# Packed small inputs, w_ada loaded uncast over two queues, an earlier norm for the next chunk, and head norms split into k and q, in an encoder layer on eight cores

### Which function is being tuned?

```python
mod = silu(c) @ w_ada + b_ada                      # split in six: shift, scale, gate, twice
h = rmsnorm(x, norm1_g) * (1 + scale) + shift
z = h @ w_in                                       # u_a, u_g, q, k, v, f
u = u_a * sigmoid(u_g)
q = rmsnorm(q per head, q_norm_g); k = rmsnorm(k per head, k_norm_g)
logf = log_sigmoid(f + b_f)
mix = concat(conv_module(u), attention(q, k, v, cumsum(logf))) @ w_out
x = x + gate1 * mix
x = x + gate2 * ((silu(h2 @ w_gate) * (h2 @ w_up)) @ w_down)    # h2: x, normed and modulated again
```

### What was edited?

- The 15 small inputs become three packed tensors, one DMA each: small_a (c, the bias of the modulation, norm gains, ones), small_b, small_c.
- x tiles 0 to 3 get a buffer of their own (xpre) and are loaded right behind small_a. The first 8 groups of w_ada are loaded as float32, four from ScalarE's queue and four from SyncE's; VectorE casts each to bf16. w_u and w_vf are issued by GpSimd once group 6 is in, w_qk once the last is cast.
- The first chunk's hT is made by 4 wide instructions on ScalarE and 4 on VectorE instead of 16 and 16.
- For later chunks the sums and modulations of tiles 2 and 3 come one step up (`SUM_AT`, `FIN_AT`), and modulations stand ahead of the step's other work on ScalarE and VectorE instead of behind it. The second tile's sum goes to PSUM bank 5 instead of 7.
- k's matmuls precede q's; square, head sum, root and gain are done on k and on q apart, at half the width.
- The forget gate's small operations move ahead of the first gate of u.

```diff
...
     Vaug = z((NT, NH, 65), BF16)
     z = Zone(130560, 179968)
     wa8 = [z((8, 256), BF16) for _ in range(8)]
-    xt3 = z((8, 128), F32)
+    xpre = z((4, 8, 128), F32)
+    z = Zone(13312, 62976)
+    wa32 = [z((8, 256), F32) for _ in range(6)]
...
+    z.at -= 16384
     w_qk, w_vf = z((8, 1024), BF16), z((8, 520), BF16)
...
     def xbuf(t):
-        return xt3 if t == 3 else xring[(t if t < 3 else t - 1) % 3][:, :, 0:rows(t)] if t < 16 else \
-            xring[0].rearrange("p a b -> p (a b)")[:, 0:512].rearrange("p (a b) -> p a b", a=8)
-
-    def xslot(t):
-        return 3 if t == 3 else (t if t < 3 else t - 1) % 3 if t < 16 else 0
+        if t < 4:
+            return xpre[:, t]
+        return xring[(t - 4) % 3] if t < 16 else xring[0].rearrange("p a b -> p (a b)")[:, 0:512].rearrange(
+            "p (a b) -> p a b", a=8)
...
-    SQ_AT, SUM_AT, FIN_AT = (0, 2, 4, 5), (1, 3, 5, 6), (2, 4, 6, 7)
+    SQ_AT, SUM_AT, FIN_AT = (0, 2, 4, 5), (1, 3, 4, 5), (2, 4, 5, 6)
+
+
+    W_ORDER = (0, 1, 2, 4, 3, 5, 6, 7)
...
     def sum_bank(t):
-        return 6 + t % 2 if t < 4 else 4 if t % 4 == 0 else 7
+        return 6 + t % 2 if t < 4 else (4, 5, 7, 7)[t % 4]
...
     def sync_program(e):
-        for t, name in ((cT, "cT"), (b_adaT, "b_adaT"), (n1gT, "n1gT"), (n2gT, "n2gT"), (ones, "ones"),
-                        (triU, "triU"), (triLs, "triLs"), (triUb[0:64], "triUb"), (masks[0:64], "masks"),
-                        (gqk, "gqk_bc"), (conv_wT, "conv_wT"), (conv_bT, "conv_bT"), (ln_gT, "ln_gT"),
-                        (ln_bT, "ln_bT"), (bf_bc, "bf_bc")):
-            e.dma_start(out=t, in_=I[name]).then_inc(*sig("consts", by=16))
-
         def load_x(t):
-            if t >= 4:
-                e.wait_ge(*at("h_lo", t - 4 if t < 7 else t - 3))
-                e.wait_ge(*at("h_hi", t - 4 if t < 7 else t - 3))
-            e.dma_start(out=xbuf(t), in_=I["xt"][t] if t < 16 else I["xst"]).then_inc(*sig(f"x{xslot(t)}", t, by=16))
+            if t >= 7:
+                e.wait_ge(*at("h_lo", t - 3))
+                e.wait_ge(*at("h_hi", t - 3))
+            e.dma_start(out=xbuf(t), in_=I["xt"][t] if t < 16 else I["xst"]).then_inc(
+                *sig(f"xp{t}" if t < 4 else f"x{(t - 4) % 3}", t, by=16))
+
+        e.dma_start(out=small_a, in_=I["small_a"]).then_inc(*sig("consts", by=16))
+        for t in range(4):
+            load_x(t)
+        for g in range(4, 8):
+            e.dma_start(out=wa32[g], in_=I["w_ada"][g]).then_inc(*sig(f"wa{g}", by=16))
+        e.dma_start(out=small_b, in_=I["small_b"]).then_inc(*sig("consts_2", by=16))
+        for t in range(4, 7):
+            load_x(t)
...
-            for c, t in ((None, 4 * j + 7), (0, 4 * j + 8), (1, None), (2, 4 * j + 9), (3, 4 * j + 10)):
+            for c, t in ((None, 4 * j + 7), (None, 4 * j + 8), (0, 4 * j + 9), (1, 4 * j + 10), (2, None), (3, None)):
...
-        for g in range(8):
-            e.dma_start(out=wa8[g], in_=I["w_ada"][g]).then_inc(*sig(f"wa{g}", by=16))
-        e.dma_start(out=identb, in_=I["ident"]).then_inc(*sig("consts_b", by=16))
-        e.dma_start(out=onesb, in_=I["ones"]).then_inc(*sig("consts_b", by=16))
-        e.dma_start(out=maskd, in_=I["maskd"]).then_inc(*sig("consts_b", by=16))
-        for c in range(4):
-            e.dma_start(out=w_u[:, c], in_=I["w_u"][c]).then_inc(*sig(f"w_u{c}", by=16))
-        e.dma_start(out=w_vf, in_=I["w_vf"]).then_inc(*sig("w_vf", by=16))
-        for hh in range(2):
-            e.dma_start(out=w_qk[:, 4 * hh:4 * hh + 4], in_=I["w_qk"][:, 4 * hh:4 * hh + 4]).then_inc(
-                *sig("w_qk", by=16))
-
+        e.dma_start(out=small_c, in_=I["small_c"]).then_inc(*sig("consts_b", by=16))
...
+        for t in range(4):
+            tree(t, sqx, "xsq", "")
+        e.wait_ge(*at("wa6"))
+        for c in range(4):
+            e.dma_start(out=w_u[:, c], in_=I["w_u"][c]).then_inc(*sig(f"w_u{c}", by=16))
+        e.dma_start(out=w_vf, in_=I["w_vf"]).then_inc(*sig("w_vf", by=16))
+        e.wait_ge(*at("wa_cast", 7))
+        for hh in range(2):
+            e.dma_start(out=w_qk[:, 4 * hh:4 * hh + 4], in_=I["w_qk"][:, 4 * hh:4 * hh + 4]).then_inc(
+                *sig("w_qk", by=16))
+        e.wait_ge(*at("consts_2"))
         e.tensor_scalar(out=gqk[:, 0:512], in0=gqk[:, 0:512], scalar1=HD ** -0.5, scalar2=None, op0=ALU.mult).then_inc(
             *sig("pool.gq"))
-        for t in range(4):
-            tree(t, sqx, "xsq", "")
         e.wait_ge(*at("mod", 7))
         e.wait_ge(*at("h_hi", 3))
         e.wait_ge(*at("h_lo", 3))
...
         def head_gain(i):
             R = rows(i)
-            e.wait_ge(*at("qk_act.rstd", i))
-            if i > 0:
-                e.wait_ge(*at("kn", i - 1))
-            e.tensor_tensor(out=Gqk[0:R].rearrange("p (h d) -> p h d", h=16),
-                            in0=gqk[0:R].rearrange("p (h d) -> p h d", h=16),
-                            in1=nst[0:R, 2].unsqueeze(2).to_broadcast([R, 16, HD]), op=ALU.mult).then_inc(
-                *sig("pool.G", i))
+            def gain(qk):
+                e.wait_ge(*at("qk_act.rstd", i, qk))
+                if i > 0:
+                    e.wait_ge(*at(("qn", "kn")[qk], i - 1))
+                elif qk == 1:
+                    e.wait_ge(*at("pool.gq"))
+                e.tensor_tensor(out=Gqk[0:R, 512 * qk:512 * qk + 512].rearrange("p (h d) -> p h d", h=NH),
+                                in0=gqk[0:R, 512 * qk:512 * qk + 512].rearrange("p (h d) -> p h d", h=NH),
+                                in1=nst[0:R, 2, 8 * qk:8 * qk + 8].unsqueeze(2).to_broadcast([R, NH, HD]),
+                                op=ALU.mult).then_inc(*sig("pool.G", i, qk))
+
+            gain(1)
...
     def scalar_program(e):
+        for g in range(4):
+            e.dma_start(out=wa32[g], in_=I["w_ada"][g]).then_inc(*sig(f"wa{g}", by=16))
...
-        for t in range(4):
-            modulate_lo(t, xbuf(t), hT[0][:, :, 128 * t:128 * t + 128], A1, B1, "")
+        e.wait_ge(*at("xr", 3))
+        for k in range(4):
+            e.activation(out=hT[0][:, k].rearrange("p (i t) -> p i t", i=4), in_=xpre[:, :, k], func=AF.Identity,
+                         scale=A1[:, k, 0:1], bias=B1[:, k, 0:1]).then_inc(*sig("h_lo", 3))
...
+        def head_square(i, qk):
+            R = rows(i)
+            e.wait_ge(*at(("q_ps", "k_ps")[qk], i))
+            if i > 0:
+                e.wait_ge(*at("qk_dve.ss", i - 1, qk))
+            e.activation(out=sqk[0:R, 512 * qk:512 * qk + 512], in_=bank(2 * (i % 2) + qk)[0:R], func=AF.Square).then_inc(
+                *sig("qk_act.sq", i, qk))
+
+        def head_root(i, qk):
+            R = rows(i)
+            h8 = slice(8 * qk, 8 * qk + 8)
+            e.wait_ge(*at("qk_dve.ss", i, qk))
+            if i > 0:
+                e.wait_ge(*at("pool.G", i - 1, qk))
+            e.activation(out=nst[0:R, 1, h8], in_=nst[0:R, 0, h8], func=AF.Ln, scale=1.0 / HD, bias=eps_t[0:R]).then_inc(
+                *sig("qk_act.ln", i, qk))
+            e.wait_ge(*at("qk_act.ln", i, qk))
+            e.activation(out=nst[0:R, 2, h8], in_=nst[0:R, 1, h8], func=AF.Exp, scale=-0.5).then_inc(
+                *sig("qk_act.rstd", i, qk))
+
...
+                if s == 0:
+                    R = rows(4 * j)
+                    m = len(tiles_of[j])
+                    e.wait_ge(*at("lf_dve.z", j))
+                    e.activation(out=et[0:R, 0:m], in_=zt[0:R, 0:m], func=AF.Exp, scale=-1.0).then_inc(
+                        *sig("lf_act.exp", j))
+                    e.wait_ge(*at("lf_act.exp", j))
+                    e.activation(out=et[0:R, 0:m], in_=et[0:R, 0:m], func=AF.Ln, bias=one_t[0:R]).then_inc(
+                        *sig("lf_act.ln", j))
                 for c, t in enumerate(nxt):
                     if SQ_AT[c] == s:
                         square(t)
+                for c, t in enumerate(nxt):
+                    if FIN_AT[c] == s:
+                        root(t, rstd[t % 2], sum_bank(t), "")
+                        modulate_lo(t, xbuf(t), hT[(j + 1) % 2][:, :, 128 * c:128 * c + 128], A1, B1, "")
                 if s < 4:
                     glu(j, s)
...
-                    e.wait_ge(*at("qk_ps", i))
-                    if i > 0:
-                        e.wait_ge(*at("qk_dve.ss", i - 1))
-                    e.activation(out=sqk[0:R], in_=bank(2 * (i % 2), 1024)[0:R], func=AF.Square).then_inc(
-                        *sig("qk_act.sq", i))
-                    e.wait_ge(*at("qk_dve.ss", i))
-                    if i > 0:
-                        e.wait_ge(*at("pool.G", i - 1))
-                    e.activation(out=nst[0:R, 1], in_=nst[0:R, 0], func=AF.Ln, scale=1.0 / HD, bias=eps_t[0:R]).then_inc(
-                        *sig("qk_act.ln", i))
-                    e.wait_ge(*at("qk_act.ln", i))
-                    e.activation(out=nst[0:R, 2], in_=nst[0:R, 1], func=AF.Exp, scale=-0.5).then_inc(
-                        *sig("qk_act.rstd", i))
```

(205 more changed lines are left out.)

22 lines of the change are left out of this document (8 added, 14 removed).

### What does the profiler show before the change?

The page is one execution under the profiler, slowest core; times in us unless marked ns, Lnnn a source line. Parts: engine busy times, 40 slices in busy tenths (PEclk is TensorE's granted clock), DMA queues, the critical chain, the costliest instruction groups (busy, mean ns, idle before and its releaser), DMA issues.

```text
span 1323.2 us, 19902 instructions; the slowest of 8 cores (1311.2 to 1323.2 us)
## 1 busy us (share of the span) xinstructions
PE 1056.9 (80%) x7142; PEld 533.1 (40%) x7142; DVE 400.6 (30%) x780; ACT 439.4 (33%) x740; POOL 238.4 (18%) x311
## 2 busy tenths in 40 slices
PE   0156777769659878888867867699999999999999
PEld 0133333334435444444444323244444444444454
DVE  0133443444351323223241465611221122111111
ACT  0253544444324545546457144511111111100000
POOL 3324332332412111111100153400000000000000
PEclk9998887879669889899956877799999999999999
DMA  9931112110443334141305931115812211043311
GB/s 153 198 85 64 64 53 76 40 48 33 56 64 60 53 48 82 30 84 33 65 1 121 272 125 75 62 32 91 148 32 51 46 32 33 0 176 120 119 57 56
DMA packets 35775, 100.57 MB, mean 76 GB/s; under 512 B 9504, under 2 KB 10208, under 8 KB 33120
## 3 DMA queue, kind: packets, MB, share of 16 engines
q0 software_dynamic: 9648, 45.73, 20.4%
q1 hardware_dynamic: 26032, 53.56, 12.6%
HBM read 118.68 MB, written 26.33 MB: 110 GB/s over the span
## 4 chain that ended last, share of the span: by engine, by line
PE 65%; DVE 9%; ACT 9%; issue 8%; DMA 3%; POOL 3%; SPq 2%; DVEq 0%; ACTq 0%; POOLq 0%
PE ps L1058 64%; DMA arena<-xt 3%; DVE arena L730 2%; ACT arena L558 2%; DVE arena L832 1%; SPq L287 1%; ACT arena L639 1%; DVE arena L892 1%; SPq L281 1%; POOL arena L414 1%; PE ps L1132 1%; ACT arena L610 1%; ACT arena L671 1%; DVE arena L983 1%; ACT arena L674 1%
## 5 line engine op out<-in xcount | busy, mean ns | idle before, releaser
L1058 PE MATMUL ps<-arena 128*128 128x512 bf16 (+8 forms) x6806 | 1034.9, 313 | 234.2 <-POOL arena L396 50.7
L1058 PEld LDWEIGHTS ps<-arena 128*128 128x128 bf16 (+2 forms) x6806 | 510.9, 105 | 751.1 <-issue 349.3
L639 ACT ACTIVATE arena<-ps 128x1024 bf16<-128x1024 f32 (+1 forms) x160 | 140.4, 892 | 133.4 <-PE ps L1058 132.9
L700 ACT ACTIVATE arena<-ps 128x512 f32<-128x512 f32 (+1 forms) x110 | 57.4, 522 | 250.4 <-PE ps L1058 249.6
L1031 DVE TENSOR_TENSOR arena<-ps,arena 128x512 bf16<-128x512 f32 (+1 forms) x110 | 63.7, 596 | 243.4 <-PE ps L1058 243.0
L558 ACT ACTIVATE arena<-arena 128x128 bf16<-128x128 f32 x128 | 52.4, 482 | 62.9 <-DVE arena L730 59.5
L392 POOL TENSOR_TENSOR arena<-arena 128x512 f32<-128x512 f32 (+1 forms) x34 | 42.5, 1249 | 144.6 <-ACT arena L540 79.1
L730 DVE TENSOR_TENSOR arena<-arena 128x1024 f32<-128x1024 f32 (+1 forms) x34 | 46.3, 1362 | 64.6 <-ACT arena L551 64.6
L1050 DVE SCALAR_TENSOR_TENSOR arena<-ps,arena 128x512 f32<-128x512 f32 x32 | 23.9, 750 | 127.7 <-PE ps L1058 117.9
L509 POOL DMA_DIRECT2D arena<-w_gu x11 | 5.9, 535 | 277.9 <-PE ps L1058 277.9
L414 POOL TENSOR_TENSOR arena<-arena 128x1024 f32<-128x1024 f32 (+1 forms) x17 | 32.3, 1901 | 75.7 <-ACT arena L618 75.7
(11 more groups left out here) (110 smaller groups left out, 476.7 us busy)
## 6 DMA issues: line engine op xcount, KB each, us to landing
arena<-xt SPq DMA_DIRECT2D x32, 512.0 KB, 9.9
arena<-w_ada POOLq DMA_DIRECT2D x24, 512.0 KB, 7.3
arena<-w_gu POOLq DMA_DIRECT2D x11, 1024.0 KB, 8.5
x_scratch<-arena SPq DMA_DIRECT2D x16, 512.0 KB, 4.4
arena<-x_scratch SPq DMA_DIRECT2D x16, 512.0 KB, 6.1
yp<-arena SPq DMA_DIRECT2D x32, 256.0 KB, 2.0
kp<-arena SPq DMA_DIRECT2D x16, 256.0 KB, 2.0
vp<-arena SPq DMA_DIRECT2D x16, 256.0 KB, 2.2
```

What stands on the lines that cost most here:

```text
L639: e.activation(out=PT[n % 3][:, 0:w], in_=bank(2 * ((n + 1) % 2), 1024)[:, 0:w], func=AF.Exp).then_inc(*sig("pt", n))
L700: e.activation(out=sil[k % 2][:, 0:n], in_=bank(bank_of("gate", f, ci))[:, 0:n], func=AF.Silu).then_inc(*sig("sil", f, ci))
L1058: return e.matmul(out=out, lhsT=lhsT, rhs=rhs, start=start, stop=stop, skip_group_check=True)
```

### What were the times without the change?

| what | value |
|---|---|
| measured, median of 3 | 1325.86 us |
| the profiled execution's own time | 1324.72 us |
| its span (slowest core) | 1323.2 us |
| spans of the 8 cores | 1311.2 to 1323.2 us |
| TensorE busy | 1056.9 us (80%) |
| VectorE, ScalarE, GpSimd busy | 400.6, 439.4, 238.4 us |
| first matmul of the input projection | 79.47 us |
| sum over each head (DVE L832, 128x16 from 128x1024), one | 1216 ns |

### What happened to the run time?

Run time went down by 5.6%.

The changed kernel takes 1249.8 us (median of 4) against 1324.0 us before: a ratio of 0.9436, 95% interval 0.9417 to 0.9456, or 74 us less.

A forecast was written before the change was run, and what follows sets the result against it. Bytes and load order were taken to bound the load phase, waits rather than TensorE itself the projection. 1326 less 13, 20 and 16 is 1277 us; with 3 us for extra instructions, 1280 us, range 1257 to 1303.

The forecast's parts named there:

- 13 us from the load phase: Load phase: x first hides the norms under the w_ada transfers, so the projection starts near 66 us, 13 us saved.
- 20 from the norm moved one step up: Input projection: moving the next norm one step up removes most of a 6.2 us wait, four times, about 20 us.
- 16 from the split chains: Input projection: split chains shorten each of 16 tiles by about half of 4.1 us, half on the path: about 16 us.
- 3 for more instructions: Whole kernel: the extra small instructions lose some of the gain, put at 3 us.
- 13 us net: Input projection: the 16 us from split head norm chains, less 3 us for the extra small instructions.
- the sum's list of waits: Input projection: TensorE waits 6.2 us for the last tile's modulate at the chunk's start, and on each tile's head norm chain.
- the head norm's chain: Input projection, each tile: square 1.02, reduce 1.22, gains 1.90 us in one chain, then q, k and the cast.
- fewer gaps should not lower the clock and may raise it: Input projection: argued from the last stage, clock 0.99 with TensorE busy 463.90 of 467.00 us; no time put on it.
- The way to a slower kernel that was feared: w_vf, behind 8 MB of uncast weights, lands after 85 us and split operations lengthen tiles: about 1338 us; slower 0.03.

### Why the time fell below the predicted range

The forecast was 1280 us with a range of 1257 to 1303: 13 us from the load phase, 20 from the norm moved one step up and 16 from the split chains, less 3 for more instructions. Measured were 1249.8 against 1324.0 us before. The parts, each by the difference of two ratios times 1326 us and, by their intervals, sure to about 4 us:

| part | forecast | measured |
|---|---|---|
| load phase (kept alone) | 13 us | 16.8 us |
| norm one step up and ahead of other work (undone) | 20 us | 28.4 us |
| split chains (undone) | 13 us net | 10.9 us |
| bank 5 and the gate's earlier place (undone) | none | 18.3 us |
| sum | 46 us | 74.4 us (whole change: 74.8) |

- **The main cause of the outcome** is that the projection's waits went: 4.4 of the 5.6% come from there. The largest single part is the next chunk's norm, moved one step up and ahead of other work. With that alone undone the kernel took 1278.6 us instead of 1249.8, and a wait of 5.9 us for the last tile's modulate stood at the start of the second chunk again. With only the new load phase the kernel took 1308.1 us, and with the norm's move on top of it 1279.4 us.
- **The step that failed** is the sum's list of waits. It took the wait of 6.2 us at a chunk's start and the head norm's chain and put nothing on two more edits: the second tile's norm sum goes to another PSUM bank, where before it stood behind the read of the forget gate's running sum out of the same one, and the gate's small operations move ahead. The trace of before shows those waits, 3.5 us for the read and 1.5 us for the gate's prefix sum in the second chunk, 15.8 us over the first four. With the old bank and the gate's old place put back the kernel took 1270.2 us, and TensorE waited 5.3 and 1.5 us in the second chunk. At 18.3 us this is the largest term of the miss. It does not carry the time out of the range alone: 1280 less 18.3 is 1262 us. With the 8.4 us by which the norm's part was too small it is 1253, below 1257.
- **The norm's part was mis-sized** at 20 us, four times "most of 6.2"; it measured 28.4. With the norm's steps undone the wait for the modulate came at three chunk starts, not four (17.5 us together), and beside it came three waits of the last tile's norm sum for the root of the third tile's norm, 10.1 us, which the sum did not have (before: 8.0 us). The forecast said that fewer gaps should not lower the clock and may raise it, and put no time on it. Over the first four chunks the whole change took the span from 253.20 to 205.17 us, 48.0 us; TensorE's busy time fell from 190.98 to 172.58 us for the same matmuls, at a granted clock of 0.97 instead of 0.85: 18.4 of the 48.0 us are matmuls that ran faster, 29.6 us are waits. With the norm's steps undone the four chunks took 228.16 us with 181.68 us busy: of the 23.0 us lost there, 9.1 are busy time. A wait is paid twice, once while it lasts and once in cold matmuls behind it. That is the mechanism the Trainium skill describes on its page TensorE: Matmul & The Clock Gate, section HAM oscillation — how this bites in real kernels: a loop whose waits, there for DMA, are long enough pays for a cold array on every turn. The trace agrees, with waits for other engines: before, four stretches of the second chunk at 0.50, each right behind a thin one or a wait, and one after.
- **That the clock is a cause and not only a sign** is borne out in part. With 146 matmuls whose results nobody reads put in front of the waits of the kernel that has only the new load phase, the clock of the second chunk went from 0.82 to 0.92 and the kernel from 1308.1 to 1302.7 us. How many microseconds the clock is worth by itself isn't isolated by that.
- **The load phase was right in mechanism and nearly in size.** The start of the projection was forecast at 66 us and came at 65.26. w_vf landed at 65.0 us, 2.3 us later than before; what went was the chain behind it. The norms, which before waited for all small inputs until 41.2 us, now started at 15.2 us. hT was ready at 53 us, 12 us ahead of w_vf, where before it was ready at 79.1, 16 us behind it. The way to a slower kernel that was feared, w_vf later than 85 us, would have needed the uncast weights to crowd it out. They did not: the load phase moved 257 GB/s of written bytes where before it moved 171 (4 MB of them are only the wider w_ada), with the DMA engines at 0.97 and 0.96. The 16.8 us measured with only the new load phase hold 15.0 us of earlier start.
- **The split chains were near their size**: 13 us net were forecast; the kernel with one chain was 11.8 us slower, 10.9 by the ratios. With whole chains TensorE waited 5.9 us in the second chunk for the cast of k (17.5 us over the first four); with split ones no such wait is left.

### What carries over to other kernels?

Before pricing a change, list every wait of the engine that bounds the stage, with how often it comes, and go through the diff for an edit that touches each one; a PSUM bank or a small chain moved in passing can be worth as much as the headline. When TensorE's granted clock in a stage is well under 1, a removed wait also shortens the matmuls behind it, so price both: here 18 of the 48 us that four chunks became shorter were busy time, for the same matmuls. Where the load phase is full of traffic, its order decides: what the last arrival is, and whether everything else is ready by then.

### What was not expected of the hardware?

The cast of one weight group on VectorE took 1.22 us alone and 2.02 to 2.29 us beside GpSimd's tree sums, and a sum of GpSimd's (L392) took 1.52 us beside a cast and 0.72 us else. From the timeline of the changed kernel's load phase (start, length, instruction):

```profile
17.77 0.72 POOL L392 TENSOR_TENSOR arena<-arena 128x256 f32<-128x256 f32 x1
...
22.11 2.29 DVE L772 CAST arena<-arena 128x2048 bf16<-128x2048 f32 x1
23.46 1.52 POOL L392 TENSOR_TENSOR arena<-arena 128x256 f32<-128x256 f32 x1
...
42.16 1.22 DVE L772 CAST arena<-arena 128x2048 bf16<-128x2048 f32 x1
```

The Trainium skill, SBUF — State Buffer, section SBUF: two separate sides, says why: the two engines share a pair of ports that one instruction holds to its end, while the other is blocked. The trace agrees: both lose time when they overlap, here up to 1.07 us a cast and 0.80 us a sum. The longer casts cost nothing, since they lie ahead of the 12 us in which hT waits for w_vf. For the longer sums this is not shown: GpSimd issues w_u and w_vf right behind the last of them, and w_vf ends the load phase; the DMA engines were busy at 0.97 over the load phase. And the gains of the load phase and of the three groups of edits in the projection added up almost without a rest (74.4 of 74.8 us), though each of the three changes the clock under the others.
